# A hybrid decoder layer: the mixer's output projection in plain fp32 instead of three products of split fp32r values

### What does this kernel compute?

```python
def hybrid_mixer(u, w_in, ...):
    proj = u @ w_in
    y_ssm = ssd_mixer(...)                       # 1024 x 512
    y_attn = swa_mixer(...)                      # 1024 x 512
    return jnp.concatenate([y_ssm, y_attn], axis=-1) @ w_out + b_out   # w_out: 1024 x 1024

h = h + hybrid_mixer(rmsnorm(h, g_mix), ...)
h = h + cross_attention(rmsnorm(h, g_cross), rmsnorm(mem, g_mem), ...)
h = h + moe(rmsnorm(h, g_ffn), ...)
return rmsnorm(h, g_final)
```

### Which lines change?

The output weights are kept as they are loaded (`w_out`, fp32), and each of the 16 products of a tile is one fp32 matmul. For the attention half the moving-in operand is `qT` itself. For the state-space half ScalarE copies the turned `y` out of PSUM to `yT`. The rounding and the rests of weights and values are gone from ScalarE and VectorE. `not_used` keeps the place of a tile that is gone.

```diff
-        wo_lo = sb("w_out_rest", [P, KD, D], F32R)
+        w_out = sb("w_out_sb", [P, KD, D])
-        wo_hi = sb("w_out_rounded", [P, KD, D], F32R)
+        sb("not_used", [P, KD, D])
-        cat_hi = sb("cat_rounded", [P, KD, P], F32R)
-        cat_lo = sb("cat_rest", [P, KD, P], F32R)
+        yT = sb("y_turned", [P, 4, P])
...
 # ScalarE, once a tile
-                if t == 0:
-                    out_weights(0)
-                else:
+                act.wait_ge(s["yT_ps"], t + 1)
+                if t:
                     act.wait_ge(s["mixed"], t)
-                act.activation(cat_hi[:, 4:8, :], qT[:, :, P * t:P * t + P], ACT.Copy).then_inc(s["cat_hi"], 1)
-                act.wait_ge(s["yT_ps"], t + 1)
-                act.activation(cat_hi[:, 0:4, :], c4(ps[4][:, :]), ACT.Copy).then_inc(s["cat_hi"], 1)
-                if t == 0:
-                    out_weights(1)
+                act.activation(yT[:, :, :], c4(ps[4][:, :]), ACT.Copy).then_inc(s["yT"], 1)
...
 # TensorE, scan(t)
-                    pe.wait_ge(s["cat_lo"], 2 * t)
+                    pe.wait_ge(s["yT"], t)
...
 # TensorE, project_out(t)
-                pe.wait_ge(s["cat_lo"], 2 * t + 2)
+                pe.wait_ge(s["yT"], t + 1)
...
                     if t == 0:
-                        pe.wait_ge(s["wo_lo"], 2 * n + 2)
+                        pe.wait_ge(s[f"w_out{n}"], 48)
+                        pe.wait_ge(s["oT_out"], NT)
+
                     for k in range(KD):
-                        m = product(ps[6 + n][:, :], [c[:, k, :] for c in (cat_hi, cat_lo)],
-                                    [w[:, k, 512 * n:512 * n + 512] for w in (wo_hi, wo_lo)], k == 0, k == KD - 1)
+                        part = yT[:, k, :] if k < 4 else qT[:, k - 4, P * t:P * t + P]
+                        m = pe.matmul(ps[6 + n][:, :], part, w_out[:, k, 512 * n:512 * n + 512], start=k == 0, stop=k == KD - 1)
...
 # VectorE: cat_rest(t, 0), cat_rest(t, 1) of each tile and out_weights(0), out_weights(1) of tile 0 are gone
```

More of the change, by code:

```diff
@@ L172, in mixer_stage @@
         u_hi, = brief(("u_rounded", [P, KD, SEQ], F32R))
-        raw_out, = brief(("w_out_raw", [P, KD, D], F32))
-        wo_lo = sb("w_out_rest", [P, KD, D], F32R)
+        w_out = sb("w_out_sb", [P, KD, D])
         raw = brief(*[(f"w_in_raw{q}", [P, D], F32) for q in range(RING)])
@@ L258, in out_weights @@
                 cols = slice(512 * n, 512 * n + 512)
-                sp.dma_start(raw_out[:, 0:4, cols], w_out_d[0:SW, cols].rearrange("(k p) n -> p k n", p=P)).then_inc(s[f"w_out{n}"], 16)
+                sp.dma_start(w_out[:, 0:4, cols], w_out_d[0:SW, cols].rearrange("(k p) n -> p k n", p=P)).then_inc(s[f"w_out{n}"], 16)
                 for g in range(2):
                     rows = w_out_d[SW + 256 * g:SW + 256 * (g + 1), cols]
-                    sp.dma_start(raw_out[64 * g:64 * g + 64, 4:8, cols], rows.rearrange("(j d) n -> d j n", d=HD)).then_inc(s[f"w_out{n}"], 16)
+                    sp.dma_start(w_out[64 * g:64 * g + 64, 4:8, cols], rows.rearrange("(j d) n -> d j n", d=HD)).then_inc(s[f"w_out{n}"], 16)
             def rows_again(f, n):
@@ L418, in decays @@
                                    bias=nacs[:, SH * t + hh:SH * t + hh + 1]).then_inc(s["decay"], 1)
[L420 to L424, removed]
             squares(0)
@@ L901, in grouped @@
                                              ALU.mult, ALU.mult).then_inc(s["yn"], 1)
[L903 to L914, removed]
             def residual(t):
@@ L978, in _ @@
                     decays(t + 1)
-                if t == 0:
-                    out_weights(0)
-                cat_rest(t, 0)
                 if t:
                     residual(t - 1)
-                cat_rest(t, 1)
-                if t == 0:
-                    out_weights(1)
             residual(NT - 1)
```

### What did one profiled run look like?

One profiled execution on the slowest core, in us unless ns is written; L12 is line 12 of the kernel. 1 busy time (PEld: TensorE's weight loads), 2 busy tenths in 40 slices (PEclk: granted clock), 3 DMA queues, 4 the chain that ended last, 5 costly groups with the idle time before them and its releaser, 6 DMA issues. The chain is left out here.

```text
span 2670.8 us, 32115 instructions
## 1 busy us (share of the span) xinstructions
PE 2351.5 (88%) x10430; PEld 1827.3 (68%) x10553; DVE 1690.3 (63%) x1931; ACT 1185.4 (44%) x1461; POOL 440.1 (16%) x438
## 2 busy tenths in 40 slices
PE   5899979979855899999999999999999999999960
PEld 4666667767744677777777777777677777777750
DVE  3167617633644595755896556999857667755568
ACT  3133433232313373543664334767635445534343
POOL 1000013310231111200221000233202111200015
PEclk9999999979976999999999999999999999999985
DMA  4400030041117595755996555999857667755558
GB/s 107 79 24 24 24 110 29 1 140 45 76 48 268 180 356 171 280 179 175 347 353 241 179 175 191 368 357 352 325 179 278 225 239 266 280 175 185 177 185 349
DMA packets 248182, 516.92 MB, mean 194 GB/s; under 512 B 39641, under 2 KB 59794, under 8 KB 247104
## 3 DMA queue, kind: packets, MB, share of 16 engines
q1 hardware_dynamic: 218626, 481.01, 51.4%
q0 software_dynamic: 21904, 34.48, 3.9%
q10 hardware_dynamic: 7598, 0.71, 0.3%
HBM read 501.68 MB, written 48.60 MB: 206 GB/s over the span
## 5 line engine op out<-in xcount | busy, mean ns | idle before, releaser
L2030 DVE TENSOR_TENSOR w_rest<-raw_piece,w_rounded 128x2048 fp32r<-128x2048 f32 x390 | 878.8, 2290 | 153.8 <-ACT w_rounded L1957 153.6
L1957 ACT ACTIVATE w_rounded<-raw_piece 128x2048 fp32r<-128x2048 f32 x390 | 727.9, 1914 | 119.0 <-issue 82.8
L1843 PE MATMUL ex_h<-w_rounded,uT 128*128 128x512 f32 x1440 | 603.5, 419 | 6.8 <-issue 6.8
L1844 PE MATMUL ex_h<-w_rest,uT 128*128 128x512 f32 x1440 | 578.4, 402 | 0.0
L1845 PE MATMUL ex_h<-w_rounded,uT 128*128 128x512 f32 x1440 | 576.7, 400 | 0.0
L1967 ACT ACTIVATE sig<-ex_h 128x256 f32<-128x256 f32 x180 | 69.3, 385 | 603.7 <-remote 342.1
L1843 PEld LDWEIGHTS ex_h<-w_rounded,uT 128*128 128x128 f32 x1440 | 277.8, 193 | 67.3 <-issue 7.1
L1845 PEld LDWEIGHTS ex_h<-w_rounded,uT 128*128 128x128 f32 x1440 | 276.0, 192 | 67.5
L1844 PEld LDWEIGHTS ex_h<-w_rest,uT 128*128 128x128 f32 x1440 | 276.8, 192 | 62.6
L1843 PE MATMUL ex_y<-w_rounded,actT 128*128 128x512 f32 x720 | 305.9, 425 | 9.3 <-DVE actT L2055 9.3
L1793 POOL TENSOR_TENSOR spare<-spare 128x1 f32<-128x1 f32 x65 | 66.5, 1023 | 1455.7 <-DVE y_rows L2091 1229.4
(11 more groups left out here) (321 smaller groups left out, 3042.0 us busy)
## 6 DMA issues: line engine op xcount, KB each, us to landing
raw_piece<-in_w SPq DMA_DIRECT2D x390, 1024.0 KB, 5.5
expert_rows<-expert_y_dram SPq DMA_DIRECT2D x8, 2048.0 KB, 9.4
w_in_raw<-in_w_in SPq DMA_DIRECT2D x14, 512.0 KB, 3.9
h_dram<-h_rows SPq DMA_DIRECT2D x8, 512.0 KB, 2.6
moe_rows_dram<-moe_rows SPq DMA_DIRECT2D x8, 512.0 KB, 3.0
h_tile<-h_dram SPq DMA_DIRECT2D x8, 512.0 KB, 10.4
out_rows<-result SPq DMA_DIRECT2D x8, 512.0 KB, 8.1
x_rows<-in_x SPq DMA_DIRECT2D x3, 1024.0 KB, 9.4
```

Of the source, the lines that this page charges most:

```text
L1843: pe.matmul(ps, lhsT[0], rhs[0], start=start, stop=False)
L1844: pe.matmul(ps, lhsT[0], rhs[1], start=False, stop=False)
L1957: act.activation(w_hi[place_ % AHEAD][:, :], raw[place_][:, :], ACT.Copy).then_inc(s["hi"], 1)
L2030: dve.tensor_tensor(w_lo[q][:, :], raw[q][:, :], w_hi[q % AHEAD][:, :].bitcast(F32), ALU.subtract).then_inc(s["lo"], 1)
```

### How fast was the old version?

| | us |
|---|---|
| time, median of 3 runs (lowest, highest) | 2672.94 (2668.43, 2673.86) |
| the profiled execution's own time | 2672.49 |
| its span in the profile | 2670.8 |
| TensorE busy (share of the span) | 2351.5 (88%) |
| VectorE busy | 1690.3 (63%) |
| ScalarE busy | 1185.4 (44%) |

### What was predicted before the run?

The prediction took TensorE to bound the kernel where the change acts: 23 us for dearer products minus 3 us of waits gave +20 us on 2672.9, so 2693 us, with a range of 2687 to 2698.

### Faster or slower?

About level: a run takes 0.4% more time than it did.

| | before | after |
|---|---|---|
| time, median of 8 runs (lowest, highest), us | 2674.19 (2668.43, 2679.29) | 2685.65 (2680.71, 2689.24) |
| ratio, 95% interval | | 1.004 [1.0028, 1.0053] |
| span of the profiled execution, us | 2670.8 | 2679.1 |

The kernel got 11.5 us slower. The interval is 7.5 to 14.2 us of 2674 us.

The account below looks back on a forecast made before the run.

Parts of the forecast that it names:

- the product on TensorE: Mixer's tile loop: one plain fp32 matmul costs 0.18 us more than three fp32r; 128 products add 23.0 us on TensorE.
- the relief: TensorE's 6.3 us of waits for the last rest, ahead of projection and scan: about half, 3 us, comes off.
- ScalarE's copy of the turned y: In the mixer's tiles this copy stays, so only about half of the 6.3 us of waits was taken off.
- the splits of the weights at tile 0: Work at the mixer's tile 0, counted with VectorE's uncovered subtraction into the 3 us taken off.
- The rival that the prediction named: VectorE's and ScalarE's chain paces the loop; all 6.3 us of waits go, about 2666 us; faster by over 0.2%: 0.02.

### Why was the prediction right in its direction and wrong in its size?

The forecast was 2693 us, +20 us, within 2687 to 2698 us. The change cost 11.5 us.

**The main cause of the slowdown is the product on TensorE, and this step held.** It said: three fp32r matmuls of 128x512 follow each other in 0.68 us, one plain fp32 matmul of that shape in 0.86 us, TensorE is always busy in the loop, so 128 products cost 23.0 us more. The trace after shows 0.86 us a product and a tile's round of 20.93 us instead of 18.10 us, 22.6 us in eight tiles. By itself, with VectorE's rests left out on both sides, plain fp32 took 2685.65 us and three fp32r matmuls 2663.95 us, 21.7 us apart, and the mixer's loop 180.1 against 157.5 us. The Trainium skill ("FP8 and Floating Point Precision", "TensorE Precision Notes") says that true fp32 is four passes through the array. The rows agree: 0.86 us is four times 0.215 us. The split took three matmuls, 0.227 us each.

**The step that failed is the relief, a term of -3 us.** It said: TensorE idles 6.3 us for the last rest, ScalarE's copy of the turned y stays, so about half comes back. Measured on the whole time, the relief is about three times that. With fp32 products, all splits and waits put back took 2695.11 us and without them the kernel takes 2685.65 us, 9.5 us less (8.2 us if each is held against the kernel before as measured beside it, 2675.4 and 2674.19 us). With fp32r products, leaving VectorE's rests out took 2663.95 us instead of 2675.4 us, 11.5 us less, with an interval of 7.5 to 16.9 us. In the mixer's loop alone the traces show 5 to 9 us. Two things were mis-sized in the term.

First, the waits. Of 6.3 us of idle time 1.0 us was left by line, and about 0.1 us of pause between two matmuls of the last tile, so 5.1 us came back and not half of 6.3 us (3.9 us of 5.0 against a second profile of the kernel before, in which a wait of 1.3 us in the second tile did not come). In the last tile TensorE had waited 2.09 us, and its matmuls now follow those before them 0.1 us later than in a full round. Ahead of the last projection it had waited 2.86 us and now waits 1.04 us. ScalarE's copy, which the prediction took for the part that stays, is only 0.60 us and runs beside the residual's two additions on VectorE, 1.29 us together; these are what is left of the wait. What went is what stood before and behind them: ScalarE's rounding and VectorE's subtraction of the attention half, without which the additions begin 0.2 us after TensorE's last transposes have begun and not 1.5 us, and the subtraction of the turned y, 0.68 us. The prediction counted the splits of the weights at tile 0 into its term too. No relief shows there: in plain fp32 the part of the loop up to the second tile's turned y took 38.5 us with them and 39.1 and 37.6 us without.

Second, the clock, which the prediction did not price at all. The pause ahead of the last projection was followed by the lower level of the clock in all three profiles that had it whole, the kernel before twice and plain fp32 with splits, and cost 1.7 us in the first of them. With matmuls put into the pauses, the granted clock stayed at 1.00 (the upper level), and the part from the last turned y to the next stage took 17.4 us instead of 19.0 and 18.8 us, while the whole time did not move measurably. With the pause cut to 1.04 us in the kernel after, the clock stayed at 1.00 as well. Behind the pause of 2.09 us one tile earlier the clock fell in one profile of three. The kernels before and after were each profiled twice. In the first pair the mixer's loop got 13.7 us longer instead of the 22.6 us of the products, so it gave back 9.0 us in all; in the second pair it got 16.3 us longer and gave back 6.4 us. Of the difference of 2.6 us, 1.6 us is the fall behind the pause of 2.09 us, which came in the first pair alone, and 0.9 us lies in the loop's first part, where the granted clock was 0.81 to 0.85 in both kernels.

**What stays open.** The mixer's loop accounts for 5 to 9 us of the relief, depending on which profiles are held against each other; the whole time shows 8 to 11.5 us. Seven traces don't show where the rest is. Outside the loop they differ by more than that whatever the kernel: the part ahead of it took 382.1 to 388.4 us and the part behind it 2116.9 to 2127.9 us. The cross attention stage, which lies behind it, took 250.9, 250.8, 251.1 and 248.4 us in the four profiles of kernels with rests (before twice, pauses filled, plain fp32 with splits) and 246.9, 249.7 and 249.6 us in the three without (after twice, three fp32r), at a clock of 0.77 to 0.83 in its first 60 us. The means are 1.6 us apart, and the spread within a group is larger. Whether the change helps there or chance does is not settled.

The rival that the prediction named (VectorE and ScalarE pace the loop) is refuted by the middle tiles. In plain fp32 five of them took 104.67 us with the splits' work on VectorE and ScalarE and 104.68 us without, and in fp32r 90.50 us with VectorE's rests and 90.53 us without.

### What carries over to other kernels?

Where TensorE is full, count passes of its array: a split into three fp32r matmuls beats one plain fp32 matmul of 128x512 (0.68 against 0.86 us), and the work of rounding and subtracting on the other engines is free as long as it hides. Size a removed wait by the timeline of the engine that caused it: what of its queue goes away, and what stays and ends last then. Look at the granted clock behind each pause too: a wait of 2.9 us at the end of a stage cost 1.7 us again afterwards. The gains of this change that the traces make firm lay where the pipeline runs dry, in the last two tiles, and its cost in every tile.

### What did the runs show of the hardware?

- The same pause of TensorE, 2.09 us in the last tile, was followed by a clock of 0.66 in the next 4 us in one execution and by 1.00 in two others. The Trainium skill ("TensorE: Matmul & The Clock Gate", Part 1, "What's actually happening") says of the warm-up that the monitor of activity runs free of the kernel, so that the number of matmuls at the low clock varies from run to run. The spread here, behind a pause, fits with that.
- Plain fp32 cost a little less than four thirds of the split. The fp32r matmuls of 512 columns start 0.227 us apart, 0.68 us for three. The two records of a plain fp32 product start 0.429 us apart, 0.86 us for both, or 0.215 us for each of the four passes that the Trainium skill ("FP8 and Floating Point Precision", "TensorE Precision Notes") gives. So a product got 26% dearer and not 33%. Why an fp32r matmul takes 0.012 us more than such a quarter was not tested.
